# Half of the gated units and four convolution tiles moved to the keys and values; squares of x summed on VectorE

## What was changed

The first 8 of the 16 chunks of the gated units come first (chunks 0 to 7), then keys and values (8 to 15), queries (16 to 23), the other gated units (24 to 31) and the gates. Their gating, the turn to channels and convolution tiles 0 to 3 lie in the block of keys and values. A convolution tile is done in two halves of 33 tokens through one small buffer. The squares of x are no longer added on GpSimd piece by piece: VectorE adds a 128 x 2048 block for each quarter of x (three additions) and folds it in two more. The mean square of the local tokens has a matmul and a bank of its own, early. Parameter loads move from ScalarE's DMA queue to SyncE's. Buffers, banks and chunk numbers of the later work move to suit; the tail of the attention and the layer norm lie four to eight chunk numbers later.

```diff
 def plan_order():
-    order = [("k", 0, 0), ("v", 0, 0), ("k", 0, 1), ("v", 0, 1), ("k", 0, 2), ("k", 0, 3), ("v", 0, 2), ("v", 0, 3)]
+    order = [("glu", n, q) for n in range(2) for q in range(DQ)]
+    order += [("k", 0, 0), ("v", 0, 0), ("k", 0, 1), ("v", 0, 1), ("k", 0, 2), ("k", 0, 3), ("v", 0, 2), ("v", 0, 3)]
     order += [("q", n, q) for n in range(2) for q in range(DQ)]
-    order += [("glu", n, q) for n in range(DQ) for q in range(DQ)]
+    order += [("glu", n, q) for n in range(2, DQ) for q in range(DQ)]
     order += [("gate", n, q) for n in range(N_GATE) for q in range(DQ)]
...
-XT_LOAD_AFTER = {1: 1, 7: 2, 11: 3}
-KV_AT = (None, 1, 5, 7)
-K_AT = 9
-CONV_AT = (32, 34, 36, 38, 41, 43, 44, 45)
-SCORES_AT = 22
-LN_MEAN_AT = 46
+XT_LOAD_AFTER = {4: 0, 9: 1, 16: 2, 20: 3}
+KV_AT = (6, 12, 14, 15)
+X_FOLD_AT = 16
+K_AT = 17
+TURN_C_KK = 2
+C_STORE_AT = (11, 37)
+CONV_AT = (12, 13, 14, 16, 39, 42, 45, 48)
+SCORES_AT = 30
+LN_MEAN_AT = 50
...
-            def accumulate(n):
-                for k in range(KQ * n, KQ * n + KQ):
-                    pool.wait_ge(x_squared, k + 1)
-                    if k == 0:
-                        pool.tensor_copy(x_acc[:, :], x_sq[:, 0, :]).then_inc(x_accumulated, 1)
-                    else:
-                        pool.wait_ge(x_accumulated, k)
-                        pool.tensor_tensor(x_acc[:, :], x_acc[:, :], x_sq[:, k % 3, :],
-                                           ALU.add).then_inc(x_accumulated, 1)
...
+            def kv_lows(n):
+                b = n % 2
+                for kk in range(KQ):
+                    k = KQ * n + kk
+                    dve.wait_ge(kv_high_ready, k + 1)
+                    dve.wait_ge(x_squared, k + 1)
+                    dve.scalar_tensor_tensor(out=kv_low[b][:, kk, :], in0=kv_x[b][:, kk, :], scalar=col("g_mix", k),
+                                             in1=kv_high[b][:, kk, :].bitcast(F32), op0=ALU.mult,
+                                             op1=ALU.subtract).then_inc(kv_low_ready, 1)
+                if n > 0:
+                    if n > 1:
+                        dve.wait_ge(x_accumulated, n - 1)
+                    dve.tensor_tensor(x_acc[:, :, :], x_acc[:, :, :], x_sq[:, :, :], ALU.add).then_inc(x_accumulated, 1)
+
+            def x_fold():
+                dve.wait_ge(x_accumulated, DQ - 1)
+                for n, half in enumerate((2, 1)):
+                    if n > 0:
+                        dve.wait_ge(x_folded, n)
+                    dve.tensor_tensor(x_acc[:, 0:half, :], x_acc[:, 0:half, :], x_acc[:, half:2 * half, :],
+                                      ALU.add).then_inc(x_folded, 1)
...
+                for half in range(2):
+                    part = slice(MIX // 2 * half, MIX // 2 * half + MIX // 2)
+                    rows = bass.AP(near.tensor, near.offset + MIX // 2 * half,
+                                   [near.ap[0], [1, MIX // 2], [1, CONV_K]])
+                    if tile + half > 0:
+                        dve.wait_ge(conv_summed, 2 * tile + half)
+                    dve.tensor_tensor(conv_prod[:, :, :], rows, taps, ALU.mult).then_inc(conv_multiplied, 1)
+                    dve.wait_ge(conv_multiplied, 2 * tile + half + 1)
+                    dve.tensor_reduce(conv[:, tile, part], conv_prod[:, :, :], AX.X, ALU.add).then_inc(conv_summed, 1)
...
+                if c == BQK_LOAD_AFTER:
+                    sp.wait_ge(k_rope_gained, 4)
+                    sp.wait_ge(rope_gained, 4)
+                    sp.dma_start(b_qk[:, :], b_in[0:V_G * WIDE].partition_broadcast(P)).then_inc(bqk_loaded, 16)
```

More of the change, by code:

```diff
@@ L117 @@
 N_COLS = _at
-XT_LOAD_AFTER = {1: 1, 7: 2, 11: 3}
-LOC_LOAD_AFTER = 3
-KV_AT = (None, 1, 5, 7)
-LOC_AT = 3
-ROPE_GAIN_AT = 4
-K_AT = 9
[L126 to L134, removed]
-CONV_AT = (32, 34, 36, 38, 41, 43, 44, 45)
[L136 to L145, removed]
-SCORES_AT = 22
+XT_LOAD_AFTER = {4: 0, 9: 1, 16: 2, 20: 3}
+KV_AT = (6, 12, 14, 15)
+LOC_TOTAL_AT = 4
+LOC_MS_AT = 7
+ROPE_GAIN_AT = 13
+X_FOLD_AT = 16
+GLU_DVE_AT = (7, 11, 30, 34)
+GLU_SIGMOID_AT = (11, 34)
+GLU_PRODUCT_AT = (11, 34)
+TURN_C_KK = 2
+TURN_C_AT = 35
+C_STORE_AT = (11, 37)
+CONV_AT = (12, 13, 14, 16, 39, 42, 45, 48)
+CONV_BIAS_AT = (17, 50)
+Q_DVE_AT = 26
+Q_ROPE_AT = 27
+TURN_Q_AT = 27
+QT_STORE_AT = 29
+K_AT = 17
+K_SQUARE_AT = (17, 17, 17, 17)
+K_NORM_AT = (17, 17, 17, 17)
+K_MS_AT = (17, 17, 17, 17)
+K_ROPE_AT = (17, 17, 17, 17)
+V_STORE_AT = 19
+TURN_K_AT = 20
+KT_STORE_AT = 23
+BGLU_LOAD_AFTER = (3, 24)
+PARAMS_LOAD_AFTER = 10
+BQK_LOAD_AFTER = 17
+GATE_LOAD_AT = (18, 49)
+SCORES_AT = 30
 MAX_AT = SCORES_AT + 4
@@ L154 @@
 O_AT = SUM_AT + 4
-LN_MEAN_AT = 46
[L157 to L162, removed]
+LN_MEAN_AT = 50
+LN_SUB_AT = 53
+LN_VAR_AT = 54
+LN_ROOT_AT = 57
+LN_SPREAD_AT = 58
+LN_SCALE_AT = 61
+SILU_AT = 62
+C_HIGH_AT = 62
 SIGMOID_AT = 58
@@ L188, in gate_bank @@
 def gate_bank(n):
-    return (2, 0, 1)[n % 3]
+    return n % 3
 KT_BANK = (4, 5, 6, 7)
 QT_BANK = (6, 7)
-C_BANK = (2, 3)
-GLU_BANK = (2, 3, 0, 1)
+Q_BANK = (0, 1)
+C_BANK = (6, 2)
+GLU_BANK = (4, 5, 2, 3)
+LOC_BANK = 7
 Y_ORDER = (2, 0, 1, 3)
@@ L214, in plan_slots @@
     return ([(-1, N_CHUNKS)] * N_RING
[L215 to L222, removed]
+            + [(-1, 20)]
+            + [(8, 24)]
+            + [(38, 66)]
+            + [(24, 40)]
+            + [(32, 78)]
+            + [(62, N_CHUNKS - 14)]
+            + [(V_END - 1, N_CHUNKS)] * 2
+            + [(V_END - 1, 44)]
+            + [(55, N_CHUNKS)] * 3
             + [(OUT_C - 1, G_FIN_C - 1)])
@@ L232 @@
 KV_SLOT = NEAR_SLOT + 1
-PROD_SLOT = KV_SLOT + 1
-V_SLOT = PROD_SLOT + 1
+GATE_SLOT = KV_SLOT + 2
+V_SLOT = GATE_SLOT + 1
 K_SLOT = V_SLOT + 3
@@ L261 @@
 X_FREE = max(c for c in range(MIX_C) if RING_SLOT[c] == X_SLOT) + 1
+GATE_FREE = max(c for c in range(MIX_C) if RING_SLOT[c] == GATE_SLOT) + 1
 ATT_FREE = max(c for c in range(MIX_C) if RING_SLOT[c] == ATT_SLOT) + 1
@@ L354, in build @@
         v_tok = at("v_tok", [TT, ATTN_KV], F32, r_v)
-        conv_prod = [at(f"conv_prod{n}", [MIX, CONV_K], F32, o) for n, o in enumerate((r_gates[1], r_kv + 24 * KB))]
+        conv_prod = at("conv_prod", [MIX // 2, CONV_K], F32, r_cn + KC * LOC * 4)
         f_gate = at("f_gate", [WIDE], F32, r_loc)
@@ L577, in load @@
                     sp.wait_ge(c_turned, 2)
+                elif s == X_SLOT:
+                    sp.wait_ge(c_turned, 1)
                 elif s == EARLY_SLOT:
@@ L610, in _ @@
                     load_xt(XT_LOAD_AFTER[c])
[L611 to L614, removed]
+                if c in BGLU_LOAD_AFTER:
+                    half = BGLU_LOAD_AFTER.index(c)
+                    if half == 0:
+                        sp.dma_start(par[:, KD:], cols[:, KD:]).then_inc(par_loaded, 16)
+                        sp.dma_start(mask[0:LOC, :], token_mask).then_inc(mask_loaded, 16)
+                    else:
+                        sp.wait_ge(chunk_used, X_FREE)
+                    for which, group in enumerate(GLU_GROUPS[2 * half:2 * half + 2]):
+                        sp.dma_start(glu[0:LOC, which, block_cols(half)],
+                                     b_in[group * WIDE:group * WIDE + WIDE].partition_broadcast(LOC)
+                                     ).then_inc(bglu_loaded, 16)
+                if c == PARAMS_LOAD_AFTER:
+                    for dst, src in ((qkg[:, :, :], qk_g.partition_broadcast(P)),
+                                     (rope_cs[:, :, :, :], rope_all),
+                                     (rope_lc[0:MIX, :, :], rope_loc)):
+                        sp.dma_start(dst, src).then_inc(attn_par_loaded, 16)
+                if c == BQK_LOAD_AFTER:
+                    sp.wait_ge(k_rope_gained, 4)
+                    sp.wait_ge(rope_gained, 4)
+                    sp.dma_start(b_qk[:, :], b_in[0:V_G * WIDE].partition_broadcast(P)).then_inc(bqk_loaded, 16)
             for i, (w, n, q) in enumerate(MIX_ORDER):
@@ L771, in loc_high_of, with loc_square @@
                 act.activation(loc_high[:, k, :], loc_xg[:, k, :], ACT.Copy).then_inc(loc_high_ready, 1)
[L773 to L788, removed]
+            def loc_square(n):
+                k = slice(KQ * n, KQ * n + KQ)
+                act.activation(loc_sq[:, k, :], loc_x[:, k, :], ACT.Square).then_inc(loc_squared, 1)
             def kv_highs(n):
                 act.wait_ge(xt_loaded[n], 16)
-                for k in range(KQ * n, KQ * n + KQ):
-                    kv_high_of(k)
-                    x_square(k)
+                b = n % 2
+                if n >= 2:
+                    act.wait_ge(x_accumulated, n - 1)
+                for kk in range(KQ):
+                    act.activation(kv_high[b][:, kk, :], kv_x[b][:, kk, :], ACT.Copy, scale=col("g_mix", KQ * n + kk)
+                                   ).then_inc(kv_high_ready, 1)
+                    act.activation((x_sq if n else x_acc)[:, kk, :], kv_x[b][:, kk, :],
+                                   ACT.Square).then_inc(x_squared, 1)
```

(167 more changed lines are left out.)

104 lines of the change are left out of this document (43 added, 61 removed).

## The program it belongs to

```
h  = RMSNorm(x) * g                                  # 512 tokens x 2048
z  = h @ W_in + b_in     # columns: q 1024 | k 512 | v 512 | u 1024 | ug 1024 | gates 4096
q, k = axial_rope(RMSNorm_head(q)), axial_rope(RMSNorm_head(k))
A  = attention(q, k, v) @ W_attn_o                   # 8 query heads, 4 key heads of 128
c  = u * sigmoid(ug)
c  = silu(LayerNorm(depthwise_conv31(c))) @ W_conv_o # 1024 channels
x  = x + (sigmoid(g_A) * A + sigmoid(g_C) * c) @ W_out
x  = x + W_down(silu(dwconv3(h2 @ W_gate)) * (h2 @ W_val)),  h2 = RMSNorm(x)
y  = RMSNorm_final(x)
```

## Where the time went without the edit

| | before |
|---|---|
| time, median of 3 | 828.45 us (828.36 to 829.93) |
| profiled execution | 828.56 us, span of its slowest core 826.8 us |
| spans of the cores | 801.7 to 826.8 us |
| PE busy | 721.2 us (87%) |
| DVE busy | 676.6 us (82%) |
| ACT busy | 546.1 us (66%) |
| POOL busy | 67.1 us (8%) |
| DMA | 248.99 MB, mean 301 GB/s |

### Its profile

How to read it: one execution, slowest core, us unless ns; L and a number is a source line. 1 busy time by engine, 2 the same in 40 slices (tenths; PEclk the granted TensorE clock), 3 DMA queues, 4 the chain that set the end, 5 groups by cost and what they waited for, 6 DMA issues and landing times.

```text
span 826.8 us, 8123 instructions; the slowest of 8 cores (801.7 to 826.8 us)
## 1 busy us (share of the span) xinstructions
PE 721.2 (87%) x3060; PEld 479.9 (58%) x3060; DVE 676.6 (82%) x573; ACT 546.1 (66%) x544; POOL 67.1 (8%) x54
## 2 busy tenths in 40 slices
PE   5899999999767899999999999886878787777776
PEld 4788876665444565566565666554555555554553
DVE  4876376877999987978888999887887878788886
ACT  4554555666674579765779867666676667666666
POOL 2552200500000010000020000000000000000000
PEclk9888888789799899999999999999999999999998
DMA  8999267998478799999999999999999999999992
GB/s 233 293 328 296 88 195 245 314 344 277 159 251 259 235 326 344 346 340 326 345 342 333 337 337 342 343 333 341 341 342 340 331 344 342 344 321 346 333 337 76
DMA packets 36605, 248.99 MB, mean 301 GB/s; under 512 B 4333, under 2 KB 5167, under 8 KB 6959
## 3 DMA queue, kind: packets, MB, share of 16 engines
q1 hardware_dynamic: 35314, 244.60, 88.5%
q10 hardware_dynamic: 1252, 3.87, 1.7%
HBM read 247.93 MB, written 0.52 MB: 301 GB/s over the span
## 4 chain that ended last, share of the span: by engine, by line
PE 40%; DMA 26%; issue 13%; DVE 13%; ACT 6%; SPq 1%; POOL 0%; ACTq 0%; POOLq 0%
DMA w_raw<-w_up_dram 17%; PE bank L1496 8%; PE bank L1497 8%; PE bank L1498 8%; DVE w_low L1113 7%; DMA w_raw<-w_down_dram 4%; ACT w_high L757 4%; PE bank L1522 4%; PE bank L1523 4%; PE bank L1524 4%; DMA g_fin<-g_final_dram 3%; DVE conv L1203 2%; DVE conv_prod L1199 2%; DMA w_raw<-w_in_dram 2%; PE bank L1507 1%
## 5 line engine op out<-in xcount | busy, mean ns | idle before, releaser
L1113 DVE TENSOR_TENSOR w_low<-w_raw,w_high 128x2048 fp32r<-128x2048 f32 x225 | 513.3, 2291 | 108.6 <-ACT w_high L757 107.2
L757 ACT ACTIVATE w_high<-w_raw 128x2048 fp32r<-128x2048 f32 x225 | 427.7, 1912 | 150.7 <-DMA w_raw<-w_up_dram 55.5
L1496 PE MATMUL bank<-w_high,loc_high 128*66 128x512 f32 (+1 forms) x224 | 96.1, 429 | 9.3 <-DVE w_low L1113 9.3
L1507 PE MATMUL bank<-w_high,u_pair 128*128 128x512 f32 x168 | 70.7, 421 | 29.4 <-DVE w_low L1113 28.9
L1497 PE MATMUL bank<-w_low,loc_high 128*66 128x512 f32 (+1 forms) x224 | 94.2, 421 | 0.0
L1498 PE MATMUL bank<-w_high,loc_low 128*66 128x512 f32 (+1 forms) x224 | 93.7, 418 | 0.0
L1507 PE MATMUL bank<-w_high,h_pair 128*128 128x512 f32 x176 | 72.6, 413 | 23.3 <-DVE w_low L1113 23.1
L1496 PE MATMUL bank<-w_high,h_high 128*66 128x512 f32 x176 | 70.3, 399 | 10.2 <-DVE w_low L1113 9.8
L1508 PE MATMUL bank<-w_low,h_pair 128*128 128x512 f32 x176 | 69.4, 394 | 0.0
L1498 PE MATMUL bank<-w_high,h_low 128*66 128x512 f32 x176 | 69.3, 394 | 0.0
L1497 PE MATMUL bank<-w_low,h_high 128*66 128x512 f32 x176 | 69.2, 393 | 0.0
(11 more groups left out here) (202 smaller groups left out, 888.7 us busy)
## 6 DMA issues: line engine op xcount, KB each, us to landing
w_raw<-w_up_dram SPq DMA_DIRECT2D x88, 1024.0 KB, 33.1
w_raw<-w_in_dram SPq DMA_DIRECT2D x63, 1024.0 KB, 9.9
w_raw<-w_down_dram SPq DMA_DIRECT2D x43, 1024.0 KB, 33.8
w_raw<-w_out_dram SPq DMA_DIRECT2D x16, 1024.0 KB, 22.6
w_raw<-w_attn_o_dram SPq DMA_DIRECT2D x8, 1024.0 KB, 20.4
w_raw<-w_conv_o_dram SPq DMA_DIRECT2D x8, 1024.0 KB, 20.5
kv_x<-xt_all_dram SPq DMA_DIRECT2D x3, 1024.0 KB, 16.8
gates<-b_in_dram ACTq DMA_DIRECT2D x2, 528.0 KB
```

Of the source, the lines that this page charges most:

```text
L757: act.activation(high, w_raw[s][:, :], ACT.Copy).then_inc(high_split, 1)
L1113: dve.tensor_tensor(low[:, :], raw[:, :], high, ALU.subtract).then_inc(low_split, 1)
L1496: pe.matmul(ps, high[:, k0 + kk, :], wh, start=start, stop=False)
L1507: pe.matmul(ps, both, w_high[:, c % N_HIGH, part], start=first and kk == 0, stop=False)
```

## Forecast, written ahead of the run

Bounds: TensorE from 40 to 140 us, VectorE from 200 to 280, DMA from 280 on. Sum: 25 + 18.3 - 18 = 25 us less, 2 us left for new waits, giving 805 us, range 793 to 820.

## Timing with the edit

Change in run time: +1.1%.

| | before | changed |
|---|---|---|
| time, median | 828.59 us (828.36 to 829.93, 4 runs) | 838.73 us (837.45 to 840.48, 4 runs) |
| ratio, 95% interval | | 1.0114 (1.0094 to 1.0134) |
| spans of the cores, profiled execution | 801.7 to 826.8 us | 828.1 to 835.5 us |
| mean granted clock of the cores | 0.945 to 0.981 | 0.857 to 0.906 |

The changed kernel is 10 us slower; 24 us faster was forecast. Some executions have cores at a lower granted clock and take some per cent longer; the medians here are over all executions, the ratios over the faster ones. On that chip the changed kernel's cores were also granted less of TensorE's 2.4 GHz clock than those of the kernel before. So it was timed again on another chip, beside the kernel before. There the ratio was the same, 1.0114, but with a wide interval, 0.9966 to 1.0262.

A forecast was written before the change was run, and what follows sets the result against it.

The forecast's parts named there:

- the price of the late start: At the keys' start: keys wait for some 12 MB, starting near 45 us, not 24.47; counted as 18 us lost.
- 2 us for new waits: At the splits behind the convolution: 2 us left in the sum for new waits.
- Eight chunks fewer afterwards: Behind keys and values: eight gated-unit chunks of 1.05 MB no longer wait there; 8 x 3.13 = 25 us less.
- Four convolution tiles out of the VectorE stage: VectorE stage, 200 to 280 us: four tiles leave it, 4 x 4.57 = 18.3 us less.
- The squares of x on VectorE: Keys and values block: additions (6.9 us) and a fold (about 2) still fit VectorE; kv_low, 1782 ns, may get shorter.
- What is won or lost ahead of the DMA-bound stretch reaches the end: From 280 us on DMA is saturated at 335 GB/s, so what is won ahead should reach the end.
- The strongest way to the other side: Key and value chunks: VectorE starves TensorE 2 us or more in each of eight, later stage not VectorE-bound: 834 us; slower 0.09.

## Looking back

### Why the prediction was wrong

All figures of this part are medians over cores with a mean granted clock of 0.965 or more, unless a core or the first measurement is named.

**The main cause.** With eight chunks of the gated units ahead of them, the keys and values start 45 us later (first matmul on `kv_low` at 53.9 us and not at 8.7), and their block ends 41 us later (146.7 against 106.1 us); it ran in 93 us instead of 97. That delay was not absorbed. Delaying the keys alone in the kernel before made the block end 31 us later and every later mark with it, and the cores took 838.6 us instead of 810.3. The loads could not run ahead meanwhile: SyncE stood 46 us in the wait for a buffer of x, which the keys and values free. The stretch from the end of the block to the last gate chunk took 211.4 us there, as in the kernel before, so the delay was neither made up nor made worse. What the change gives back afterwards is less than 41 us: the stretch from the end of the block to the last gate chunk fell from 211.4 to 179.6 us, by 31.8 us. Left over are 8.8 us at the last gate chunk and 6 us at the end.

**The step that failed: the price of the late start.** The forecast read the start of the keys in the kernel before as 24.47 us, from the chain of waits, put the new start at 45 us, and counted 18 us. The new start was misjudged by 8 us: 53.0 us in the first measurement. The old one was misread by 15 us: at 24.47 us the second chunk began, the first was at work from 8.35 us, and its first matmul on `kv_low` started at 9.4 us. 18, 15 and 8 make the 41 us measured. The chain of waits shows the last releasers, not the first use of a tile; the first and last start of the matmuls on `kv_low` would have shown it. With 41 us in place of 18 the forecast's own sum would have been 2 us less time and not 25, and with its 2 us for new waits no change. Why the new start came 8 us later than counted is not shown; in the first measurement 15.15 MB had been moved by 52 us, where the forecast counted 12 MB for the start.

**Eight chunks fewer afterwards: right direction, priced too high.** Each was priced at 3.13 us, DMA's rate of a later stage. With the order changed, the convolution not moved and the later biases of the gated units loaded from ScalarE's queue, the stretch behind the block fell from 211.4 to 191.6 us: 19.8 us, or 2.5 us for each chunk, not 25. Which engine sets this rate is not shown. VectorE had 18 us less to do in that stretch (185.8 and 167.7 us on one core of each kernel), which is eight of its subtractions of 2.29 us, but TensorE had 17 us less too (184.5 and 167.2), and neither was busy throughout. Where the eight chunks had stood, the saving was larger: the sixteen gated chunks there took 58.0 us, the eight left there 29.5, so 28.5 us were won, and some 9 of these were lost again by the last gate chunk. The attention and the layer norm lie four to eight chunk numbers later in the changed order, so more of them falls behind those chunks; that this took the 9 us is likely and not shown.

**Four convolution tiles out of the VectorE stage: right, smaller.** 18.3 us were counted. Putting them back behind the keys and values made the kernel slower by 13.1 us (828.3 against 815.2 us, both with the biases loaded from ScalarE's queue), so they are worth 13. The moved tiles did fit beside the keys: the block took 104.4 us with them and 103.7 without, in the first measurement. In the kernels compared a tile is done in halves and takes 4.88 us, so the four are 19.5 us of VectorE's work, and some 6 us of that cost nothing. With the tiles put back VectorE was still idle for 24 of the 191 us of the stretch; where the 6 us were hidden is not settled.

**The squares of x on VectorE: right.** Moved alone they changed nothing (808.2 against 809.7 us). The 128x512 `kv_low` subtraction went from 1.78 to 0.75 us once GpSimd no longer added beside it. The Trainium skill, "SBUF — State Buffer", section "SBUF: two separate sides", says that a VectorE operation with two SBUF inputs and a GpSimd operation that reads SBUF share a port pair as an exclusive lock, and that the later one waits; the 1.78 and 0.75 us agree with that. The gain of 1 us in each of 16 operations was worth nothing: with the squares moved alone the block of keys and values ended at 106.2 us, not at 106.1.

**What is won or lost ahead of the DMA-bound stretch reaches the end: right.** The 30.9 us of the late keys at the last gate chunk were 29.3 us at the last chunk. It just worked against the change.

**The strongest way to the other side was put elsewhere.** The forecast saw it in splits starved behind the convolution, 2 us in each chunk. The block itself lost 0.7 us in the first measurement, and at a like clock it was 4 to 5 us shorter than before. The suspect that the trace after pointed to, SyncE standing 39 us in a wait with all loads behind it and DMA at 28 GB/s, was not the cause either: without that wait the typical core took 814.8 us instead of 815.6. From 240 to 280 us VectorE is busy 39.1 of 40 us and DMA caught up there (share 1.00, and 0.71 in the kernel without the wait). The slowest core of an execution was some 4 us better without the wait, in three executions against two; that stays open.

The sum to the last gate chunk: the block ends 40.6 us later, less 19.8 us for eight chunks, less 12.0 us for the rest of the stretch (convolution, and the stopped loads), makes 8.8 us. The first measurement showed 10 us for the slowest core, at unlike clocks; at a like clock the typical core differs by 6.

### What to carry to other kernels

Before work is put ahead of a block that holds one engine, look at when that block starts and what its delay costs. Here TensorE needs some 90 us for the keys and values, and the loads can run only a few buffers ahead of it. The work put ahead delayed their end by 41 us and was repaid with 2.5 us a chunk. Read a start time from the first instruction on the tile, not from the chain of waits. And price a moved piece up to a mark that both kernels share: eight chunks shortened their own stretch by 28.5 us, but the time to the last gate chunk by 19.8 only.

### What the runs showed of the hardware

- The granted clock differed between chips and executions more than the kernels did. In the first measurement all cores of the changed kernel were at 0.857 to 0.906; on the next chip the same kernel's cores were nearly all at 0.97. Cores 0 and 1, 2 and 3, 4 and 5, 6 and 7 mostly showed nearly the same clock: in the kernel before, from 40 to 140 us, cores 4 and 5 were granted 0.81 while cores 6 and 7 had 0.98 and 0.97. In the kernel before a pair at 0.93 to 0.96 took a median of 822.1 us where cores at 0.965 or more took 809.7 (same chip). Why the first chip granted less is open.
- In the first measurement the changed kernel had a granted clock of 0.87 on its slowest core from 400 to 800 us, and DMA was at 339 GB/s, as in the kernel before at 1.00. A lower clock costs little where DMA is saturated: from the last gate chunk to the last chunk the cores took 484.7 us (median) there and 482.7 us on the other chip at 0.97. Ahead of that it costs more: the last gate chunk was done at 340.1 us there and at 326.3 us on the other chip.
- An idle DMA queue need not be a loss. A wait of 36 us of SyncE, with 113 GB/s moved from 140 to 180 us, cost the typical core under 1 us; DMA made up for it later, where it had slack (share 1.00 against 0.71 from 240 to 280 us).
